# POOL's norm roots placed between its residual additions

**Profiler page.** How to read it: one execution, slowest core, us unless ns; L and a number is a source line. 1 busy time by engine, 2 the same in 40 slices (tenths; PEclk the granted TensorE clock), 3 DMA queues, 4 the chain that set the end, 5 groups by cost and what they waited for, 6 DMA issues and landing times.

```text
span 3576.7 us, 50243 instructions
## 1 busy us (share of the span) xinstructions
PE 3259.1 (91%) x17996; PEld 3023.7 (85%) x17996; DVE 2649.0 (74%) x3153; ACT 1598.2 (45%) x2802; POOL 1065.7 (30%) x547
## 2 busy tenths in 40 slices
PE   0999898979998999978999999699999999898997
PEld 0899797969998998857998998599899988897997
DVE  8888886667886886476886887688778786766333
ACT  3444565234444444254444444344444465524332
POOL 5444302423432441002442443144334310331000
PEclk9999899989999999999999999799999999998999
DMA  5455320023553553203553554245345531012332
GB/s 238 165 205 211 122 102 1 25 112 135 206 211 124 205 205 145 103 30 124 205 205 141 194 205 162 77 189 213 151 165 210 195 110 49 6 51 94 131 125 77
DMA packets 62625, 502.74 MB, mean 141 GB/s; under 512 B 6272, under 2 KB 14464, under 8 KB 16304
## 3 DMA queue, kind: packets, MB, share of 16 engines
q1 hardware_dynamic: 60368, 493.12, 35.7%
q0 software_dynamic: 2144, 8.11, 0.6%
HBM read 496.48 MB, written 4.72 MB: 140 GB/s over the span
## 4 chain that ended last, share of the span: by engine, by line
PE 81%; DVE 11%; POOL 2%; issue 2%; ACT 2%; DMA 0%; DVEq 0%; POOLq 0%; ACTq 0%
PE bank L1581 72%; PE bank L1741 6%; DVE xT_lo L1178 1%; DVE res_tmp L1229 1%; POOL rstd L633 1%; DVE xT_hi L1177 1%; POOL rstd L632 1%; DVE mod_junk L398 1%; DVE split_lo L1119 1%; DVE lb L1331 1%; PE bank L1834 1%; PE bank L1692 1%; DVE sub_prod L1353 0%; DVE bb L1354 0%; DVE at_small L1471 0%
## 5 line engine op out<-in xcount | busy, mean ns | idle before, releaser
L1581 PE MATMUL bank<-xT_hi,split_hi 128*128 128x384 f32 (+1 forms) x3344 | 1142.8, 342 | 30.2 <-DVE xT_lo L1178 27.6
L1581 PE MATMUL bank<-xT_lo,split_hi 128*128 128x384 f32 (+1 forms) x3344 | 1133.7, 339 | 0.0
L1581 PE MATMUL bank<-xT_hi,split_lo 128*128 128x384 f32 (+1 forms) x3344 | 1133.3, 339 | 0.0
L413 POOL TENSOR_TENSOR mod_prod<-mod_raw,cond 128x1024 f32<-128x1024 f32 x266 | 765.1, 2897 | 1088.7 <-ACT mod_prod L419 1019.2
L1119 DVE TENSOR_TENSOR split_lo<-raw,split_hi 128x1024 fp32r<-128x1024 f32 x644 | 768.8, 1223 | 285.9 <-ACT split_hi L779 285.9
L398 DVE SCALAR_TENSOR_TENSOR mod_junk<-mod_raw,cond 128x1024 f32<-128x1024 f32 x270 | 840.2, 3112 | 21.2 <-DVE mod_junk L398 20.3
L779 ACT ACTIVATE split_hi<-raw 128x1024 fp32r<-128x1024 f32 x644 | 653.8, 1052 | 401.7 <-DMA raw<-ffn_w 232.7
L1581 PEld LDWEIGHTS bank<-xT_hi,split_hi 128*128 128x128 f32 (+1 forms) x3344 | 630.0, 188 | 48.0 <-DVE xT_lo L1178 36.0
L1581 PEld LDWEIGHTS bank<-xT_lo,split_hi 128*128 128x128 f32 (+1 forms) x3344 | 630.4, 189 | 8.8 <-issue 0.4
L1581 PEld LDWEIGHTS bank<-xT_hi,split_lo 128*128 128x128 f32 (+1 forms) x3344 | 629.4, 188 | 1.1
L856 ACT ACTIVATE hid_hi<-hidden 128x384 fp32r<-128x384 f32 x176 | 92.4, 525 | 771.5 <-DVE hidden L1201 771.5
(11 more groups left out here) (241 smaller groups left out, 3516.1 us busy)
## 6 DMA issues: line engine op xcount, KB each, us to landing
raw<-ffn_w SPq DMA_DIRECT2D x176, 1536.0 KB, 7.6
mod_raw<-mod_w SPq DMA_DIRECT2D x134, 1024.0 KB, 4.8
raw<-a_in_w SPq DMA_DIRECT2D x20, 1536.0 KB, 6.4
raw<-b_in_w SPq DMA_DIRECT2D x8, 1536.0 KB, 6.5
mod_first<-mod_w SPq DMA_DIRECT2D x10, 1024.0 KB, 22.7
raw<-a_out_w SPq DMA_DIRECT2D x4, 1536.0 KB, 7.9
raw<-b_out_w SPq DMA_DIRECT2D x2, 1536.0 KB, 6.0
raw<-a_in_w SPq DMA_DIRECT2D x2, 1152.0 KB, 5.3
```

Source lines behind the costliest of these rows:

```text
L413: eng.tensor_tensor(buf, weights[:, t], cond[:, 1], ALU.mult).then_inc(mod_count("mult", m, 1)[0], 1)
L1581: ins = pe.matmul(out, lhsT, rhs, start=start and i == 0, stop=stop and i == 2)
```

**Starting point.**

| | before |
|---|---|
| time, median of 3 | 3579.95 us |
| the profiled execution: time, span | 3578.53 us, 3576.7 us |
| granted TensorE clock, mean | 0.966 |
| TensorE busy | 3259.1 us (91%) |
| VectorE busy | 2649.0 us (74%) |
| ScalarE busy | 1598.2 us (45%) |
| POOL busy | 1065.7 us (30%) |
| chain that ended last: PE, DVE, POOL | 81%, 11%, 2% |
| TensorE idle at L1605 until xhat of L1166 | 133.3 us in 34 waits, the longest 81.7 |

**Computes.**

```python
def _rms(x, g):
    xf = x.astype(F32)
    y = xf * lax.rsqrt(jnp.mean(xf * xf, axis=-1, keepdims=True) + EPS) * g.astype(F32)
    return y.astype(x.dtype)
def _adanorm(x, g, shift, scale):
    return _rms(x, g) * (1.0 + scale) + shift
def _half_ffn(x, m, j0, g, wg, wu, wd):
    h = _adanorm(x, g, m[:, :, j0], m[:, :, j0 + 1])
    f = (jax.nn.silu(h @ wg) * (h @ wu)) @ wd
    return x + 0.5 * m[:, :, j0 + 2] * f
...
    for i in range(DEPTH):      # for the context and the latent tokens alike
        ffn; x = x + m[:, :, 5] * mixer(_adanorm(x, ...)); ffn
    y = _rms(x, final_g)
```

**Patch.** POOL's function for the roots takes one tile instead of doing all three. POOL's residual function now does, after the addition of tile t, the root of tile t - 1 for the next stage, and after the last addition the root of the last tile. The roots of the first stage stay in front of it. The last roots, for the final norm, are also in the residual function, and the load of final_row moves ahead of the last stage's residual. No other engine's program changes.

```diff
-        def norm_root(r):
-            for t in range(NT):
-                pool.wait_ge(sumsq_ready, NT * r + t + 1)
-                root(slice(t, t + 1), D, rstd_ready)
+        def norm_root(r, t):
+            pool.wait_ge(sumsq_ready, NT * r + t + 1)
+            root(slice(t, t + 1), D, rstd_ready)
 
         def residual(r):
+
             for t in range(NT):
                 pool.wait_ge(res_prod, 6 * r + 2 * t + 1)
                 pool.tensor_tensor(x[:, t, 0:512], x[:, t, 0:512], res_tmp[:, 2 * t % 3], ALU.add).then_inc(res_pool, 1)
+                if t:
+                    norm_root(r + 1, t - 1)
+            norm_root(r + 1, NT - 1)
...
         for r in range(NORMS):
             kind = ("ffn", "abca"[r // 3], "ffn")[r % 3]
-            norm_root(r)
+            if r == 0:
+                for t in range(NT):
+                    norm_root(0, t)
...
+            if r == NORMS - 1:
+                pool.wait_ge(gate_mm, 4 * NORMS)
+                pool.dma_start(final_row[:], inp["final_g"].to_broadcast([P, D])).then_inc(count_in, 16)
             residual(r)
 
-        pool.wait_ge(gate_mm, 4 * NORMS)
-        pool.dma_start(final_row[:], inp["final_g"].to_broadcast([P, D])).then_inc(count_in, 16)
-        norm_root(NORMS)
```

**Forecast.** TensorE was taken to bound the stage after each hand-over, idling there behind POOL's chain of roots. Twelve hand-overs at 1.0 us give 12 us: 3579.95 - 12 = 3568 us, between 3563.5 and 3574.

**Effect.**

| | before | after |
|---|---|---|
| time, median of 10 runs each, same chip | 3578.42 us (3575.92 to 3581.19) | 3568.89 us (3566.28 to 3572.45) |
| the profiled execution: time, span | 3578.53, 3576.7 us | 3568.08, 3566.3 us |
| busy us: TensorE, VectorE, ScalarE, POOL | 3259.1, 2649.0, 1598.2, 1065.7 | 3260.1, 2648.1, 1598.1, 1065.4 |
| granted TensorE clock, mean | 0.966 | 0.966 |
| chain that ended last: PE, DVE, POOL | 81%, 11%, 2% | 81%, 11%, 1% |

What follows compares the result with a forecast made beforehand.

Steps and rivals of the forecast that it cites:

- root 0 fits into POOL's gap and delays nothing: POOL before its third addition, gap 1.23 us: root 0 runs from 396.3 to 397.8, about when that addition begins.
- the feared way to the other side: Roots 0 and 1 wait or run slow; third addition slips 1 us or so per hand-over, 3590 us; chance slower 0.02.
- tile 2 is scaled 1.0 us earlier: Each hand-over: root 2 waits for ScalarE's sum alone, ends by 402.0, so VectorE scales tile 2 about 1.0 us earlier.
- the last hand-over, into the final norm, gains 1.0 us: Program end: final_row loads a stage earlier, the last root sets VectorE's start near 3565.1, about 1.0 us earlier.
- nearly all of it stays: Stages after hand-overs: VectorE's long work unchanged, TensorE bounds the stage and starts earlier, so nearly all of 12 us stays.

**Why the prediction was right, and where it was not.**

The main cause of the measured outcome is one root's place in POOL's program. Root 0, ready early, stood behind POOL's third addition; put in front of it, into a gap in which POOL idled, it cut 1.19 us (11.28 to 10.09 us, from the first residual product to the scaling of tile 2) from each of eleven hand-overs. With that part alone the kernel took 3572.42 in place of 3579.88 us; with the load of final_row moved alone it took 3577.58 us, no measurable difference.

- That root 0 fits into POOL's gap and delays nothing: right, with some luck. The forecast's own times had it end at 397.8, 0.4 us after the third addition had begun in the kernel before. It took 0.52 and 0.55 us in place of the 0.76 and 0.56 reckoned, and ended at 396.63, as the third addition began. In all twelve hand-overs that addition began 5.75 to 5.80 us after the first product, as before (5.76 to 5.80), so the feared way to the other side, an addition held up by a late square, did not happen.
- That tile 2 is scaled 1.0 us earlier: right in mechanism, mis-sized; it measured 1.19 us. The prediction let root 2's first step take up to 0.76 us, as in the trace of the kernel before. It took 0.50 us: that step ended 0.05 us after VectorE's running instruction, and VectorE now scales tiles 0 and 1 without a pause, so it is through sooner. The Trainium skill, "SBUF — State Buffer", section "SBUF: two separate sides", says that VectorE and GpSimd (POOL) share a pair of ports as an exclusive lock, not a bandwidth split: it is contended by a VectorE instruction in a two-port mode, or one with two SBUF inputs beside a POOL instruction that reads SBUF, and who comes second is fully blocked. The traces agree as to the second one's wait: POOL's first step took 0.75 us beside VectorE's scaling, 0.50 us beside its last part, 0.19 us with VectorE idle; an extra 1.27 us product put in its place took 1.59 us; and VectorE's additions ended 0.55 us behind POOL's in every hand-over. Root 1's power, though, began 0.08 us before VectorE's scaling and took 0.86 in place of 0.55 us.
- That the last hand-over, into the final norm, gains 1.0 us once the load of final_row is out of the way: right, 1.14 us. With the load alone moved, VectorE started at 10.15 in place of 10.95 us, so 0.80 us are the load's and 0.34 us the roots'.
- That nearly all of it stays, since TensorE bounds the stages and merely starts earlier: this step failed. 14.3 us were won in the hand-overs and the median fell by 9.5 us; even the far end of the interval is 12.9 us. In the profiles the eleven stages behind the hand-overs took 4.7 us longer in sum: two FFN stages, the attention stage, the pooling stage and the first token mixer 0.9 to 1.7 us each, while two FFN stages and the last mixer took 0.4 to 0.8 us less. A known delay put into the same place passed on in full as far as the intervals tell: 15.0 us of it cost 12.5 us (give or take 5), 44.5 us cost 45.8 us. So no fixed share is lost.
- What took it is, by the profiles, for the greater part the granted TensorE clock. Behind a hand-over, in which TensorE idles, it lies at 0.50 (1.2 GHz) for stretches that do not start with the hand-over, and a stage that is moved by 1.2 us can meet more of them. Shown for the pooling stage: its last 18 matmuls began 1.20 us sooner, counted from the first product of the hand-over, but at 0.50 in place of 1.00; from the second start to the last they took 3.41 in place of 1.89 us, and the stage ended 0.5 us later than before; with filler matmuls on TensorE in the hand-over they ran at full clock again and the stage took 42.26 us in place of 44.06 (before: 42.38). Shown also by a stage with equal instructions in two kernels, 284.42 us in one and 285.62 us in the other, with a clock of 0.50 in place of 0.71, and 0.82 in place of 1.00, where the two drift apart. In the five FFN stages that differed, up or down, the difference arose in the first 30 us, where their stretches at 0.50 lie; the 250 us behind were equal within 0.1 us. Over the eleven stages the sum of one minus the granted clock grew from 88.2 to 99.6 us, while in the hand-overs in front of them it fell from 14.8 to 6.6 us. The Trainium skill, "TensorE: Matmul & The Clock Gate", Part 1, calls the throttled clock the default that activity lifts, and says that how much of a kernel runs cold varies from run to run with the state of the gate at its start; the equal stage in two kernels agrees with it. The ten run times of the changed kernel spread over 6 us, but no run shows how much of that spread is the clock's.

That the median of 3568.89 us lies so near the forecast of 3568 us is luck in part. 14.3 us were won in the hand-overs where 12 were forecast, two thirds of it was kept where nearly all was, which makes 9.5 us; and the kernel before came out at 3578.42 us in ten runs, 1.5 us under the 3579.95 us that the forecast began from.

What stays open: where in the stages the time is given back was read from one profile of each kernel, and the filler's effect on the time (a difference of 11.7 us with it, 9.5 us without) is inside the uncertainty, so how much of the loss is fixed and how much changes from run to run isn't settled. The first token mixer's stage took 390.64 us in place of 389.67 us, at less time short of clock (15.4 in place of 17.7 us). That need not come from the change: in the same stage and in the last mixer's, the kernel before and the one with only the load of final_row moved, which have the same instructions there, came 0.75 and 1.1 us apart in the first 109 us, evenly and with the clock at 1.00 in both from 20 us on. Over all eight profiles the first mixer's stage took 389.67 to 392.84 us and the last mixer's 389.79 to 393.35 us. What causes it is not known.

**What to carry to other kernels.**

Where an engine does several short things for tiles that become ready one by one, put each into its program at the place where its input is ready and the engine would idle, not in a loop of its own behind the rest: one such move was worth 1.19 us in each of eleven places here. Take the size from the chain that is left, not from the work that was moved: here that is ScalarE's last square, and ahead of it VectorE's last addition, which ends 0.55 us behind POOL's third. Whether POOL's additions could be made to hold it less was not tested. And do not book time won in a hand-over as time won at the end: where TensorE idles there, the granted clock behind it can decide what share is kept, here 0.65 of 14.3 us, so look at the clock window by window behind each idle stretch.

**What the runs showed of the hardware that was not expected.**

- A short POOL instruction (128x1) took 0.19 us with VectorE idle, and ended 0.04 to 0.06 us after VectorE's running instruction otherwise: it took up to 0.76 us in the hand-overs and up to 1.04 us in front of the first stage. This held beside VectorE's scaling of a tile and beside its additions of two tiles alike (0.51 us beside the latter).
- VectorE's 128x512 addition took 1.26 to 1.30 us beside POOL's addition of the same shape and ended 0.55 us behind it in all 36 pairs of every profile.
- A higher mean clock was not a shorter time: filler matmuls in the hand-overs raised the mean granted clock from 0.966 to 0.974 and left the kernel before at a ratio of 0.9994, as the time at 0.50 moved from idle time into matmuls.
- The attention stage took 228.8 to 229.0 us in the three profiles with 11.9 us short of clock from 24 us behind the scaling of tile 2 on, 229.5 us in the one with 13.7, and 230.0 to 231.3 us in the four with 15.4. The stretches come in steps, and so do the times.
